# A gated delta rule scan that applies the inverse to the residual, with projection products in its waits

**Profile.** How to read it: one execution, slowest core, us unless ns; L and a number is a source line. 1 busy time by engine, 2 the same in 40 slices (tenths; PEclk the granted TensorE clock), 3 DMA queues, 4 the chain that set the end, 5 groups by cost and what they waited for, 6 DMA issues and landing times. The chain is left out here.

```text
span 2626.7 us, 43611 instructions
## 1 busy us (share of the span) xinstructions
PE 2123.4 (81%) x16471; PEld 1406.4 (54%) x16471; DVE 722.0 (27%) x1857; ACT 503.3 (19%) x1115; POOL 147.9 (6%) x174
## 2 busy tenths in 40 slices
PE   5999999995984777777777889999757777777767
PEld 4466666665434555555554455544445555555543
DVE  1555555553013111111112235540221111111122
ACT  3233333331111000000003323330200000000031
POOL 1111111111001000000001000000010000000010
PEclk8999999995997767777677999999966677677779
DMA  3733323322506999999984111113369999999831
GB/s 84 103 72 88 85 87 93 94 46 70 197 23 248 385 384 379 378 388 390 388 325 159 49 43 30 30 57 154 129 251 374 380 383 385 384 379 377 319 136 40
DMA packets 213675, 549.17 MB, mean 209 GB/s; under 512 B 69968, under 2 KB 149712, under 8 KB 196848
## 3 DMA queue, kind: packets, MB, share of 16 engines
q1 hardware_dynamic: 184240, 514.64, 55.5%
q10 hardware_dynamic: 24768, 16.94, 2.1%
q0 software_dynamic: 4608, 16.78, 1.7%
HBM read 502.51 MB, written 45.78 MB: 209 GB/s over the span
## 5 line engine op out<-in xcount | busy, mean ns | idle before, releaser
L480 PEld LDWEIGHTS bank<-w_ring,xT 128*32 128x32 f32 x8064 | 355.1, 159 | 72.9 <-issue 53.4
L480 PE MATMUL bank<-w_ring,xT 128*32 128x128 f32 x8064 | 387.3, 372 | 1.2 <-DVE xT L523 1.2
L1632 PE MATMUL bank<-hT,w_ring 128*128 128x512 f32 x768 | 343.6, 598 | 0.0
L464 PE MATMUL bank<-ident,big 32*128 32x32 f32 x256 | 85.1, 415 | 283.2 <-DMA big<-rows_in 283.2
L498 PE MATMUL bank<-w_ring,hTe 128*32 128x256 f32 x2016 | 230.4, 603 | 39.9 <-DVE hTe L537 39.9
L464 PEld LDWEIGHTS bank<-ident,big 32*128 32x128 f32 x256 | 70.0, 320 | 321.2 <-DMA big<-rows_in 257.2
L1286 PE MATMUL bank<-w_ring,big 128*128 128x512 f32 x512 | 224.1, 601 | 6.9 <-PEq L1555 5.9
L1632 PEld LDWEIGHTS bank<-hT,w_ring 128*128 128x128 f32 x768 | 142.9, 192 | 160.6 <-issue 159.9
L527 DVE TENSOR_TENSOR um<-bank,half 128x128 f32<-128x128 f32 x128 | 37.3, 291 | 614.9 <-ACT sg L554 614.9
L558 ACT ACTIVATE y<-bank 128x256 f32<-128x256 f32 x128 | 49.1, 383 | 712.4 <-PE bank L498 705.2
L1286 PEld LDWEIGHTS bank<-w_ring,big 128*128 128x128 f32 x512 | 98.5, 193 | 132.5 <-issue 132.5
(11 more groups left out here) (303 smaller groups left out, 2423.3 us busy)
## 6 DMA issues: line engine op xcount, KB each, us to landing
w_ring<-in_moe_w_gate_up SPq DMA_DIRECT2D x127, 2048.0 KB, 20.0
w_ring<-in_moe_w_down SPq DMA_DIRECT2D x127, 1024.0 KB, 22.1
big<-rows_in SPq DMA_DIRECT2D x129, 128.0 KB, 22.1
rows_out<-y ACTq DMA_DIRECT2D x516, 32.0 KB, 6.6
w_ring<-in_gdn_w_in SPq DMA_DIRECT2D x16, 1024.0 KB, 6.7
rows_in<-rank SPq DMA_DIRECT2D x8, 1536.0 KB, 10.0
w_ring<-in_gdn_w_in SPq DMA_DIRECT2D x16, 512.0 KB, 4.8
w_ring<-in_ple_w_gate SPq DMA_DIRECT2D x2, 4096.0 KB, 12.9
```

The costliest lines, as they stand in the source:

```text
L464: pe.matmul(g.bank[j][:, 0:SLOTS], m.xs[i][:, 0::KD], g.ident[0:SLOTS, 0:SLOTS], start=True, stop=True)
L480: last = pe.matmul(g.bank[2 + j][32 * q:32 * q + 32, 0:P].rearrange("p (h c) -> p h c", h=2), m.xT[j][:, k, :], w[:, q], start=k == 0, sto ...
L1632: last = pe.matmul(g.bank[PROJ[tile]][:, :], weights(tile)[:, k, :], g.hT[:, k, :], start=k == 0, stop=k == KD - 1)
```

**Starting point.**

| what | value |
|---|---|
| time, median of 3 (lowest, highest) | 2616.61 us (2613.53, 2617.29) |
| profiled execution: its own time, its span | 2628.38 us, 2626.7 us |
| TensorE (PE) busy over the span | 2123.4 us, 81% |
| VectorE (DVE) busy | 722.0 us, 27% |
| ScalarE (ACT) busy | 503.3 us, 19% |
| granted TensorE clock, mean | 0.831 |
| one pair, 306 to 377 us: TensorE busy, clock | 70.51 of 71.00 us, 1.00 |
| the same stretch: VectorE, ScalarE busy | 38.95 us, 25.57 us |

**Computes.**

```
kk = einsum('bhnid,bhnjd->bhnij', k_beta, k) * decay
lower = where(strict, kk, 0.0) + eye(c)
rhs = concatenate([v * beta, k_beta * exp(g)], axis=-1)
u, w = solve(lower, rhs)                 # T = inverse of lower, u = T (beta v), w = T (beta e^g k)
...
def step(state, inp):
    v_new = u_c - w_c @ state
    o = q_in @ state + qk @ v_new
    state = state * g_end + k_out^T @ v_new
    return state, o
```

**Change tried.** The scan no longer uses W = T (beta e^G k). For each chunk after the first, TensorE takes k S, VectorE makes the residual r = beta v - beta e^G (k S), TensorE takes T r and ScalarE copies it out as v_new. The eight products of W, their two evictions and GpSimd's scaling of k are gone. The column table holds the negative of beta e^G. Of the 28 projection products that stood while the diagonal blocks are solved, 22 stay (slot 2 has 14 where it had 20), and six stand singly in the scan: one after each of the first three chunks' T products and one ahead of the T products of chunks 1 to 3. The Silu of the last gate tile comes after the scan's copies, since its projection now ends in the scan. In the scan the two state products come ahead of the two output products.

```diff
--- before.py
+++ after.py
@@ -1312,7 +1312,7 @@
 NL = len(LEVELS)
 BLK = 16
 NB = P // BLK
-BETA, NBETA, G, BEG = range(4)
+BETA, NBETA, G, NBEG = range(4)
 (PQ, PK, PV0, PV1, PZ0, PZ1) = range(6)
 
 
@@ -1330,7 +1330,7 @@
     s.zn = [tile() for _ in range(2)]
     s.zw = [tile() for _ in range(2)]
     s.qT, s.kT, s.kn = tile(), tile(), tile()
-    s.vb, s.kbg, s.kout, s.E, s.eG, s.QKT, s.qin, s.TT, s.W, s.vn = (
+    s.vb, s.r, s.kout, s.E, s.eG, s.QKT, s.qin, s.TT, s.W, s.vn = (
         [tile() for _ in range(2)] for _ in range(10))
     s.A_all = parts[1](2 * T, P)
     left[1] -= 2 * SEQ
@@ -1487,7 +1487,7 @@
         done(dve, put(BETA, s.bt))
         done(dve, put(G, s.Gc))
         done(dve, dve.tensor_scalar(s.tab[:, :, NBETA, :], s.tab[:, :, BETA, :], -1.0, None, ALU.mult))
-        done(dve, dve.tensor_tensor(s.tab[:, :, BEG, :], s.bt.rearrange("p t h -> p h t"),
+        done(dve, dve.tensor_tensor(s.tab[:, :, NBEG, :], s.tab[:, :, NBETA, :],
                                s.eGc.rearrange("p t h -> p h t"), ALU.mult))
         dve.wait_ge(bm, 8)
         dve.wait_ge(lm, 2 * NL + 1)
@@ -1505,8 +1505,8 @@
 
     S = {n: g.sem("gd_" + n) for n in
          ("squares norms_sum norms qk v_turned tables decay_out decay_in v_beta decay_diff exp_diff exp_G k_turned kk kq "
-          "k_nat k_beta k_out A_raw A diag_out diag_in solved inv_out inv_in QKT_raw QKT q_in end_decay z_now TT first_product W YT T_turned T "
-          "w_product w_neg v_product v_new o state_product state o_squares o_sums o_rstd o_normed o_gated "
+          "k_nat k_out A_raw A diag_out diag_in solved inv_out inv_in QKT_raw QKT q_in end_decay z_now TT first_product W YT T_turned T "
+          "k_state residual v_product v_new o state_product state o_squares o_sums o_rstd o_normed o_gated "
           "projected conv_first conv_step silu z_next conv_w").split()}
     gates = gates_programs(nc, g, s)
     w_in = s.w_in
@@ -1542,7 +1542,7 @@
         return v.rearrange("p t (n c) -> p t n c", c=1 << lv)
 
 
-    FILL = [8, 8, 20] + [2] * (2 * NL)
+    FILL = [8, 8, 14] + [2] * (2 * NL) + [1] * 6
     PROJ = (0, 1, 4, 6, 0, 1)
     SOLVE = 2 * (BLK - 2) + 2
     assert sum(FILL) == 6 * KD
@@ -1713,35 +1713,40 @@
                         last.then_inc(S["YT"], 1)
                     fill(4 + 2 * li)
 
-                for i in range(2):
-                    wait(pe, "TT", 2 + 2 * NL, it, 2 * NL + i + 1)
-                    wait(pe, "k_beta", 2, it, i + 1)
-                    each(bank[2 + i], s.kbg[i], s.TT[i]).then_inc(S["w_product"], 1)
                 for c in range(T):
+                    if c > 0:
+                        for i in range(2):
+                            wait(pe, "state", 6, it, 2 * (c - 1) + i + 1)
+                            pe.matmul(bank[5 + 2 * i][:, 1, :], s.kT[:, c, :], s.S[i][:, :], start=True, stop=True)\
+                                .then_inc(S["k_state"], 1)
+                        for i in range(2):
+                            pe.matmul(bank[4 + 2 * i][:, c, :], s.S[i][:, :], s.qin[i][:, c, :], start=True, stop=False)
+                    if c > 0:
+                        fill(2 + 2 * NL + 2 * c)
                     for i in range(2):
                         if c == 0:
-                            wait(pe, "w_neg", 2, it, i + 1)
+                            wait(pe, "TT", 2 + 2 * NL, it, 2 * NL + i + 1)
+                            rhs = s.vb[i]
                         else:
-                            wait(pe, "v_new", 8, it, 2 * (c - 1) + i + 1)
-                        last = pe.matmul(bank[2 + i][:, c, :], s.TT[i][:, c, :], s.vb[i][:, c, :], start=True, stop=c == 0)
-                        if c > 0:
-                            wait(pe, "state", 6, it, 2 * (c - 1) + i + 1)
-                            last = pe.matmul(bank[2 + i][:, c, :], s.W[i][:, c, :], s.S[i][:, :], start=False, stop=True)
-                        last.then_inc(S["v_product"], 1)
+                            wait(pe, "residual", 6, it, 2 * (c - 1) + i + 1)
+                            rhs = s.r[i]
+                        pe.matmul(bank[2 + i][:, c, :], s.TT[i][:, c, :], rhs[:, c, :], start=True, stop=True)\
+                            .then_inc(S["v_product"], 1)
+                    if c == 0:
+                        wait(pe, "q_in", 2, it, 2)
+                        wait(pe, "QKT", 2, it, 2)
+                        wait(pe, "k_out", 2, it, 2)
+                        wait(pe, "T", 2 * NL, it, 2 * NL)
+                    if c < T - 1:
+                        fill(3 + 2 * NL + 2 * c)
                     for i in range(2):
-                        if c == 0:
-                            wait(pe, "q_in", 2, it, i + 1)
-                            wait(pe, "QKT", 2, it, i + 1)
-                            wait(pe, "k_out", 2, it, i + 1)
-                            wait(pe, "T", 2 * NL, it, 2 * (NL - 1) + i + 1)
-                        if c > 0:
-                            pe.matmul(bank[4 + 2 * i][:, c, :], s.S[i][:, :], s.qin[i][:, c, :], start=True, stop=False)
                         wait(pe, "v_new", 8, it, 2 * c + i + 1)
-                        pe.matmul(bank[4 + 2 * i][:, c, :], s.vn[i][:, c, :], s.QKT[i][:, c, :], start=c == 0, stop=True)\
-                            .then_inc(S["o"], 1)
                         if c < T - 1:
                             pe.matmul(bank[5 + 2 * i][:, 0, :], s.kout[i][:, c, :], s.vn[i][:, c, :], start=True, stop=True)\
                                 .then_inc(S["state_product"], 1)
+                    for i in range(2):
+                        pe.matmul(bank[4 + 2 * i][:, c, :], s.vn[i][:, c, :], s.QKT[i][:, c, :], start=c == 0, stop=True)\
+                            .then_inc(S["o"], 1)
                 if more:
                     norms_sums(n)
                 for i in range(2):
@@ -1803,7 +1808,7 @@
 
             def tables(n):
                 if not first(n):
-                    wait(dve, "k_beta", 2, n - 1, 2)
+                    wait(dve, "residual", 6, n - 1, 6)
                 dve.tensor_copy(s.st[:, :, :, :], s.tab[:, bass.ds(2 * n, 2), :, :]).then_inc(S["tables"], 1)
 
             def head_pair(it, more):
@@ -1877,6 +1882,12 @@
                             dve.scalar_tensor_tensor(out=s.S[i][:, :], in0=s.S[i][:, :], scalar=s.ge[i][:, c:c + 1],
                                                      in1=bank[5 + 2 * i][:, 0, :], op0=ALU.mult, op1=ALU.add)\
                                 .then_inc(S["state"], 1)
+                    for i in range(2):
+                        wait(dve, "k_state", 6, it, 2 * c + i + 1)
+                        wait(dve, "v_beta", 2, it, i + 1)
+                        dve.scalar_tensor_tensor(out=s.r[i][:, c + 1, :], in0=bank[5 + 2 * i][:, 1, :],
+                                                 scalar=s.st[:, i, NBEG, c + 1:c + 2], in1=s.vb[i][:, c + 1, :],
+                                                 op0=ALU.mult, op1=ALU.add).then_inc(S["residual"], 1)
                 if more:
                     tables(n)
                     decay(n)
@@ -1990,17 +2001,15 @@
                 if more:
                     silu_z(n, 0)
                 if more:
-                    silu_z(n, 1)
                     squares(n)
-                for i in range(2):
-                    wait(act, "w_product", 2, it, i + 1)
-                    act.activation(s.W[i], bank[2 + i], ACT.Copy, scale=-1.0).then_inc(S["w_neg"], 1)
                 for c in range(T):
                     for i in range(2):
                         wait(act, "v_product", 8, it, 2 * c + i + 1)
                         if c == 0 and not first(it):
                             wait(act, "o_gated", 2, it - 1, i + 1)
                         act.activation(s.vn[i][:, c, :], bank[2 + i][:, c, :], ACT.Copy).then_inc(S["v_new"], 1)
+                if more:
+                    silu_z(n, 1)
                 for i in range(2):
                     wait(act, "o", 8, it, 7 + i)
                     act.activation(s.W[i], bank[4 + 2 * i], ACT.Square).then_inc(S["o_squares"], 1)
@@ -2044,7 +2053,7 @@
                     pool.tensor_copy(s.ge[i][:, :], s.eG[i][:, :, P - 1]).then_inc(S["end_decay"], 1)
                 for i in range(2):
                     if not first(it):
-                        wait(pool, "w_product", 2, it - 1, i + 1)
+                        wait(pool, "state_product", 6, it - 1, 5 + i)
                     wait(pool, "k_nat", 1, it, 1)
                     wait(pool, "exp_diff", 4, it, 3 + i)
                     pool.tensor_tensor(s.kout[i], s.kn, s.E[i][:, :, P - 1:P].to_broadcast([P, T, P]), ALU.mult)\
@@ -2057,8 +2066,6 @@
                 for i in range(2):
                     wait(pool, "QKT_raw", 2, it, i + 1)
                     pool.tensor_tensor(s.QKT[i], s.QKT[i], rows(g.tri[:, :]), ALU.mult).then_inc(S["QKT"], 1)
-                    wait(pool, "tables", 1, it, 1)
```

(1 more changed line is left out.)

**Outcome.** New time over old: 1.0218, so slower.

The changed kernel takes 2669.77 us, median of four (2665.44 to 2682.30), against 2615.07 us for the kernel before (2611.89 to 2617.29). The ratio is 1.0218 with a 95% interval of 1.0181 to 1.0255: slower by 54.7 us.

What follows compares the result with a forecast made beforehand. TensorE was taken to bound the delta stage, only just. Per pair -2.2 + 5.2 + 0.8 = +3.8 us, seven times +27 us, plus +20 us for the clock, gave 2664 us, range 2638 to 2688 us.

Steps and rivals of the forecast that it cites:

- the six leave a wait of 4.9 us behind while adding 5.2 us to the scan: Moved projection products: TensorE waits about 4.9 us for the inverses where they stood; they add 5.2 us per pair in the scan.
- The clock term: Level 0 and its fills, behind each pair's wait: half clock adds 3 us, seven times, +20 us.
- The step that was mis-sized: Scan: -2.2 us per pair for W and its negation wait, +0.8 us for the added VectorE leg, mostly last chunk.
- the terms -2.2 and +0.8: Scan, us per pair: W's sixteen records (1.8) and negation wait (0.43) removed; 0.8 left unhidden of the added PE-VectorE leg.
- the sum for the delta stage, 47 us: Delta stage, seven pairs: +27 us from -2.2, +5.2 and +0.8 us per pair, and +20 us for the clock.
- The rival: Delta-stage solve: inverses come 5 us earlier, the pair gains about 1.4 us, 2606 us; any faster result had chance 0.03.

**Why the prediction was right, and where a step was off.**

**The main cause.** The products that were moved had covered a chain that TensorE's own work does not shorten: the diagonal blocks' two round trips through DRAM and their solve on VectorE. From the first DMA of the diagonal blocks to level 0, the first products that need the inverses, a pair takes 20.6 us before and 20.5 us after the change (319.77 to 340.38 us, 339.38 to 359.92 us), with 56 projection records in front of level 0 or 44. The six products taken away there became a wait, 35.1 us over the seven pairs that have a next pair to fill with, while the same six, 36.1 us, were added to the scan. Each wait put TensorE at half clock for most of level 0: 23.4 us more in the three levels of block products, as the kernel with the wait filled shows below. Against this stand 16.1 us that the changed scan saves (2.3 us in each of seven pairs). In the sum, the seven pairs took 539.6 us where they took 495.2 us, 44.5 us of the 45.1 us by which all that lies ahead of the output projection, the delta stage, grew: 20.0 us more in W and scan (36.1 less 16.1), 25.0 us more in the levels, 0.5 us less from the sums for the norms to level 0. Of the 25.0 us, 1.6 us were there at full clock too; the convolution that now stands later is the likely reason, not a shown one.

**The cause is the move and not the formula.** With the six products moved in the old scan, and no new formula, the kernel took 2672.5 us, 53.3 us over the kernel before. With the new formula and the products left beside the solve it took 2623.6 us, a ratio of 1.0018 (0.9981 to 1.0056), and its delta stage was 9.1 us shorter, 4.5 us of it in the seven pairs. With the new formula and six products in the scan, but taken from the six slots within the levels, one from each, and not from beside the solve, it took 2618.9 us, so products in the scan are not the cause either. The forecast that the six leave a wait of 4.9 us behind while adding 5.2 us to the scan held: the trace has 5.0 us and 5.16 us.

**The clock term held in kind and was a little small.** It was put at 3 us per pair, by an idle stretch elsewhere in the kernel before. With six useless products in the wait, and nothing else different, the clock stayed at 1.00, level 0 took 7.2 us on average where it took 10.6 us, and the levels of the seven pairs together were 23.4 us shorter: 3.3 us per pair. The kernel took 2642.1 us. In the Trainium skill, the page "TensorE: Matmul & The Clock Gate", section "HAM oscillation — how this bites in real kernels", describes a kernel in which TensorE waits between groups of matmuls and begins every group at the lower clock. This trace agrees: level 0's first records took 3.64 to 3.67 us behind all seven waits, and 1.9 us where none stood.

**The step that was mis-sized** is the scan. The prediction took 2.2 us per pair off for W and allowed 0.8 us for waits that the additional VectorE leg would leave open, mostly in the last chunk. Measured, W and the wait for its negation were 2.37 us. The new scan without its six products is 8.41 us long, with 0.46 us of wait in the last chunk, and the old scan was 8.36 us: the additional leg left 0.05 us. So a pair gained 2.3 us, not the 1.4 us that the terms -2.2 and +0.8 make. Of these 2.3 us, 0.6 us came with the move, for which a Silu was put behind the scan's copies: with the products moved and the old formula kept, W and scan took 10.09 us without the six, where they took 10.73 us. The two errors, scan and clock, had opposite signs, and the sum for the delta stage, 47 us, came close to the 45.1 us measured partly by luck: 27 us were forecast without the clock and 19.5 us measured, 20 us were forecast for the clock and 23.4 us measured, and 1.6 us of the levels were not forecast.

**What the prediction left out** is the kernel behind the delta stage. It took that part as fixed. The kernel slowed by 54.7 us and the delta stage by 45.1 us, so some 10 us of the medians lie behind it. The two profiled executions are the other way there, 1951.2 us against 1959.3 us of span. The difference lies in the experts' gate and up products, whose two stretches, one in each layer, took 17.5 us less in the changed kernel's execution; without them the rest is 9.4 us longer (855.8 us against 846.4 us). In it the 64 records of the second layer's router ran at half clock, 13.0 us for 7.3 us. Over the kernels measured here, this rest is 846.4 to 851.2 us with no router at half clock and 862.1 to 865.2 us with two. Products put ahead of the router did not keep its clock up, and the kernels with them took 2679.8 us (with the change) and 2626.3 us (with the formula alone). The cause of this part stays open.

**The rival**, that the inverses come 5 us earlier when fewer products run beside the solve, did not happen: from the first DMA of the diagonal blocks to level 0 it was 20.6 us with 28 products beside the solve and 20.5 us with 22.

**What to carry to other kernels.**

Filling work placed beside a chain of round trips has a price where it is taken from: before moving it, compare the time at which it ends with the time at which the chain ends, and take only what stands beyond. Here the two ended within half a microsecond of each other, while the slots behind each half of a level had a product each to spare: taking the six from there gave the scan its filling, left no wait in six of the seven pairs and made each pair 2.3 us shorter than in the kernel before. A new wait of TensorE should be priced with the work behind it at half clock, and a gain in one stage should be looked for in the whole kernel's time, as that one left it at 2618.9 us against 2619.2 us. A clock that comes back is not equally quick each time, so its cost is better added up over all pairs than read from one.

**What the hardware showed beside that.**

- Useless products paid: twelve records of 128x512 in a wait that had to be sat out anyway took 27.6 us off the kernel (2669.8 to 2642.1 us); 23.4 us of that is the clock of the products behind them.
- The clock can fall behind busy stretches too. With 5.4 us of products and 3.7 us of transposes at 1.00 ahead, and a gap of 1.88 us, the clock fell within the first layer's router, at 839.7 us, and its 64 records took 12.5 us; in the kernel before, behind an idle stretch of 7.1 us and slower transposes, they took 7.3 us at 1.00. So the same 64 records ran at either level in kernels that differ only in what came before.
- Equal waits were not followed by equally long stretches at half clock. Behind the seven waits of 4.9 to 5.3 us the clock was back 5.7 to 8.6 us after level 0 had begun. The page "TensorE: Matmul & The Clock Gate" of the Trainium skill, section "What's actually happening", says that the point at which the clock rises varies by 500 ns either way, with where the first matmul lands. This case agrees that the point varies, but by more: 2.9 us between the earliest and the latest.
- With the last pair's 22.9 us of idle time the clock stayed at 0.50 through all three levels of 64-column products (623 to 648 us of the kernel before), though TensorE was busy throughout, and came back at 651.4 us, 28.1 us after level 0 had begun. With the new formula and all 28 products beside the solve it came back 18.6 us after, behind an idle time as long.
